# A deferred queue for the row-sum additions on VectorE, a running sum kept by block, and two token chunks that share the last weights

## The chip, the cores and the metric

The kernel runs on the 8 cores of one Trainium2 chip, one batch row to a core, with no exchange between cores. The metric is the device time of the slowest core in microseconds, as a median of several runs.

## The reference, cut to what matters

One layer of a hybrid encoder, for 2048 prompt tokens and 64 sample tokens of each batch row. x feeds three gated branches, whose outputs are merged and projected.

```python
z = x @ w_in                       # q, k, v, f, gates, conv B/C/h, mem q: 14348 columns
logf = log_sigmoid(f + fox_bf); cum = cumsum(logf)
# A) 12 heads x 128, causal; the sample part also reads a cache of 1024
s = q.k * 128**-0.5 + cum[q] - cum[k];  o_fox = softmax(mask(s)) @ v
# B) y = B * conv3(C * h)          1536 channels
# C) 4 heads x 256 over 256 memory tokens
g1, g2, g3 = split(sigmoid(x @ w_merge + b_merge))
m = g1*(o_fox*silu(g_fox) @ w_fox_out) + g2*(... @ w_conv_out) + g3*(... @ w_mem_out)
y = layernorm(alpha * x + m @ w_o)
```

Outputs are y, the new k, v and logf, the conv tails, and the memory's keys and values.

## The kernel before

**Stages on TensorE.** The tokens are held in six blocks of 352 columns (TB), paired into three groups p of 704. Every input projection is a pair of 128-column weight chunks against a group, done as seven block products in place of eight (unit, L666): 56 matmuls of 352 columns, with sums of weights (wsum) and of x (xsum) made by VectorE beforehand, and each result drained through two alternating tiles T. The order is: the first keys, values and queries with the forget logits (p1, stream, drain_f, d2); gates and memory keys (order1); attention, tile by tile, with the remaining query, key and value projections as filler between its matmuls (order2 and class Att); the convolution with the memory attention between (order3); the merge gates (order4, p4f); then the three output projections for each of 16 row pieces j and 3 groups p (the list OU), and last the product with w_o, token chunk by token chunk of 128, with the layer norm.

**Who sets the order.** Every engine runs its instructions in the order in which the program emits them, and waits where an operand isn't there. That order is made by a planner (class Em, L330): a clock that advances by the time of each emitted matmul, a heap of due times, and a ledger fr that holds when each other engine would be free. E.later(us, f) runs f at a due time, E.op and E.dma append an instruction at once, and when(flags, f) runs f as soon as the named flags are set. Nothing is measured while the kernel runs: if a real engine is later than the plan, what stands behind it in its queue is late too. SyncE (SP) carries the plain transfers in such a queue, GpSimd (POOL) those that change the type, beside its arithmetic.

**Names (Res) make the waits.** An instruction waits for the last writer of each name it touches, and a writer also for the readers. In d2 (L944) the scan of block tb writes cumP under one name r_cum; the transfer of that block to cum_scr reads the same name.

**Attention.** There are 60 blocks: for each head the query blocks 0, 1, 4 (the sample), 2, 3. A block below 4 has 4*qb plain key tiles and 4 on the diagonal. A plain tile: scores in PSUM bank 4 or 5, exponential on ScalarE into one of six tiles pt, an addition of pt to the row-sum tile acc on VectorE (g2), and the product with v into bank 6. A diagonal tile first needs a VectorE update of the bank with the running sums cq (d1), then the exponential, the addition (ad) and the product into bank 7. When all additions of a block are in, GpSimd splits acc into hi and lo (hl), TensorE sums them over the partitions, ScalarE makes the reciprocal, and GpSimd multiplies it with the gate tile sg. acc has two buffers. att_kv (L1074) opens the key and value tiles ten pairs into order1; att_init (L1098) opens everything else when order1 is through. open_head (L1127) issues five transposing transfers of a head's values (vt), open_block (L1147) a block's loads of q, cq and sg.

**Weight sums.** In unit, the last of three groups sets the flags wsf right after the matmuls that read a sum tile, and the next pair's sums are emitted then.

**Output projections.** load_a (L1667) loads one branch u for one group p from a_scr on SP. In p4f the last two merge pairs run group by group, and load_a(0, p) and load_a(1, p) follow groups 0 and 1; four more loads follow at once behind the loop. The gate tiles g (7 buffers) come on SP too, one for each u, p, j. The product tiles tr lie where the tiles T were. A product of 2 x 352 columns takes a pair of banks, four pairs in turn.

**The last product.** w_o comes in 16 pieces of 128 rows: 0 to 7 by load_wob into space of their own, 8 to 15 through the weight ring. Chunk 0 runs piece by piece over four banks, as the pieces land; each later chunk runs bank by bank. At the end SP waits for every transfer counter of the program in turn (emit, L128 to L130).

## Time and profile before

| what | value |
|---|---|
| median of 3 runs | 3241.08 us (3237.96 to 3241.51) |
| the profiled execution | 3237.7 us; its slowest core spans 3235.7 |
| spans of the 8 cores | 3207.5 to 3235.7 us |
| busy, share of the span | TensorE 95%, VectorE 46%, ScalarE 40%, GpSimd 21% |
| chain that ended last | TensorE 84%, DMA 7%, issue 3%, ScalarE 2%, VectorE 2% |

The page is of the slowest core. A busy TensorE is one with matmuls in flight; the granted clock tells whether they run at 2.4 or at 1.2 GHz (1.0 or 0.5). A line number is often a helper's (L156 and L153 are all matmuls, L183 all two-tensor operations), so the tiles' names tell the places apart. An idle time in brackets belongs to the engine in front of the instruction.

### The profile page before, as it was taken

The page shows a single profiled execution, that of the slowest core. Times are in us where ns is not written, and L with a number is a line of the kernel's source. Part 1 is how long each engine was busy: PE and PEld are TensorE (multiplying, and loading weights), DVE is VectorE, ACT ScalarE, POOL GpSimd, SP SyncE. Part 2 cuts the span into 40 slices and gives each one's busy share as a digit, 9 for nine tenths or more (in the row PEclk, how much of TensorE's full clock was granted, in tenths as well). Part 3 has the DMA queues.
Part 4 walks back from the last instruction along what each step waited for, and adds up shares of the span by engine and source line. Part 5 has one row for each costly group of instructions (what it writes and reads, how often), then busy time and mean ns, then how long its engine had stood idle before and what let it go on. Part 6 is the DMA issues. An engine that isn't in the chain of part 4 may idle for free.

```text
span 3235.7 us, 58419 instructions; the slowest of 8 cores (3207.5 to 3235.7 us)
## 1 busy us (share of the span) xinstructions
PE 3081.9 (95%) x19938; PEld 1916.8 (59%) x19938; DVE 1503.2 (46%) x2163; ACT 1281.2 (40%) x2538; POOL 667.3 (21%) x822
## 2 busy tenths in 40 slices
PE   7999878899999998999999999999998899999997
PEld 4566545555555555666666666666665566665443
DVE  2211157778777784545454522222221344443565
ACT  1233376666666675444444444444443000000111
POOL 2001024334444442222222210000000000000233
PEclk8999989999999999999999999999999999999999
DMA  9567747877777855333342344445467766669742
GB/s 151 122 158 160 164 121 142 159 150 147 163 165 147 150 101 123 85 69 86 68 89 65 78 107 139 128 130 131 130 169 218 230 171 174 167 164 219 265 169 92
DMA packets 229850, 458.55 MB, mean 142 GB/s; under 512 B 69660, under 2 KB 123628, under 8 KB 222840
## 3 DMA queue, kind: packets, MB, share of 16 engines
q0 software_dynamic: 59776, 165.88, 30.7%
q1 hardware_dynamic: 169784, 288.93, 28.8%
q8 instruction: 165, 2.70, 0.3%
q14 instruction: 125, 1.02, 0.1%
HBM read 440.00 MB, written 163.08 MB: 186 GB/s over the span
## 4 chain that ended last, share of the span: by engine, by line
PE 84%; DMA 7%; issue 3%; ACT 2%; DVE 2%; SPq 1%; POOL 1%; DVEq 0%; ACTq 0%; POOLq 0%
PE bank L156 63%; PE bank L153 21%; DMA g_scr<-T 2%; DMA xT<-xT 1%; DMA v_scr<-vT_o 1%; DMA vT_o<-T 1%; ACT pt L173 1%; DVE acc L183 1%; DMA ring<-w_o 1%; ACT L173 1%; DMA mv_scr<-mvT_o 1%; DMA q<-q_scr 1%; SPq L1136 1%; DVE bank L191 0%; DMA cum_scr<-cumP 0%
## 5 line engine op out<-in xcount | busy, mean ns | idle before, releaser
L156 PE MATMUL bank<-xT,wsa 128*128 128x352 bf16 x3696 | 661.5, 315 | 18.3 <-DVE wsa L183 17.2
L183 DVE TENSOR_TENSOR T<-bank,es 128x704 f32<-128x704 f32 x237 | 210.5, 888 | 741.1 <-PE bank L156 677.8
L156 PEld LDWEIGHTS bank<-xT,wsa 128*128 128x128 bf16 x3696 | 361.2, 98 | 218.6 <-issue 22.7
L178 ACT ACTIVATE bank<-bank 128x352 f32<-128x352 f32 x711 | 320.6, 451 | 402.7 <-PE bank L156 395.6
L153 PE MATMUL bank<-a,ring 128*128 128x352 bf16 x3072 | 461.8, 314 | 11.3 <-DVE tr L183 11.3
L153 PEld LDWEIGHTS bank<-a,ring 128*128 128x128 bf16 x3072 | 301.7, 98 | 171.4 <-issue 11.7
L156 PE MATMUL bank<-xT,psa 128*128 128x352 bf16 x1968 | 354.8, 316 | 0.0
L156 PE MATMUL bank<-xs,psb 128*128 128x352 bf16 x1824 | 329.0, 315 | 11.1 <-ACT bank L178 11.1
L156 PE MATMUL bank<-xs,wsa 128*128 128x352 bf16 x1848 | 331.7, 314 | 5.7 <-ACT bank L178 5.6
L156 PE MATMUL bank<-xs,psa 128*128 128x352 bf16 x1776 | 319.0, 314 | 9.9 <-ACT bank L178 9.9
L156 PE MATMUL bank<-xT,psb 128*128 128x352 bf16 x1824 | 324.5, 313 | 0.0
L183 DVE TENSOR_TENSOR acc<-acc,pt 128x512 f32<-128x512 f32 (+3 forms) x396 | 269.8, 681 | 84.0 <-ACT pt L173 62.7
L173 ACT ACT_TABLE_LOAD x52 | 66.7, 1283 | 556.7 <-DVE mv L1906 500.9
L156 PEld LDWEIGHTS bank<-xT,psa 128*128 128x128 bf16 x1968 | 191.0, 99 | 110.7 <-issue 8.6
L183 DVE TENSOR_TENSOR tr<-bank,g 128x704 f32<-128x704 f32 x144 | 128.3, 892 | 258.4 <-PE bank L153 223.1
L156 PEld LDWEIGHTS bank<-xs,psb 128*128 128x128 bf16 x1824 | 177.4, 98 | 110.4 <-issue 13.2
L156 PEld LDWEIGHTS bank<-xs,wsa 128*128 128x128 bf16 x1848 | 178.4, 98 | 108.5 <-issue 12.5
L156 PEld LDWEIGHTS bank<-xs,psa 128*128 128x128 bf16 x1776 | 172.8, 98 | 106.8 <-issue 12.9
L156 PEld LDWEIGHTS bank<-xT,psb 128*128 128x128 bf16 x1824 | 177.6, 98 | 96.3 <-issue 0.2
L156 PE MATMUL bank<-q,kT 128*128 128x512 bf16 (+4 forms) x492 | 167.7, 348 | 46.1 <-ACT pt L173 30.3
L173 ACT ACTIVATE pt<-bank,nb 128x512 bf16<-128x512 f32 x288 | 189.1, 686 | 27.5 <-PE bank L156 24.0
L156 PE MATMUL bank<-pt,vb 128*128 128x512 bf16 (+4 forms) x492 | 165.3, 347 | 3.9 <-DVE ab L183 3.9
(171 smaller groups left out, 3338.2 us busy)
## 6 DMA issues: line engine op xcount, KB each, us to landing
g_scr<-T SPq DMA_DIRECT2D x72, 704.0 KB, 4.2
g<-g_scr SPq DMA_DIRECT2D x144, 352.0 KB, 4.5
psb<-w_in POOLq DMA_DIRECT2D x52, 512.0 KB, 8.8
psa<-w_in POOLq DMA_DIRECT2D x50, 512.0 KB, 7.1
x<-xp SPq DMA_DIRECT2D x16, 1024.0 KB, 5.8
y_p<-x SPq DMA_DIRECT2D x16, 1024.0 KB, 3.9
kT_o<-T SPq DMA_DIRECT2D x36, 352.0 KB, 6.9
vT_o<-T SPq DMA_DIRECT2D x36, 352.0 KB, 7.2
```

The source lines that it names most:

```text
L153: return lambda e: e.matmul(out, lhsT=lhsT, rhs=rhs, start=start, stop=stop)
L156: return lambda e: e.matmul(out, lhsT=lhsT, rhs=rhs, start=start, stop=stop, skip_group_check=True)
L173: return lambda e: e.activation(out=out, in_=in_, func=func, **kw)
L178: return e.activation(out=out, in_=in_, func=AF.Copy)
L183: return lambda e: e.tensor_tensor(out=out, in0=in0, in1=in1, op=op)
L1136: E.dma(SP, lambda e: e.dma_start_transpose(out=A.vb[i][:, c0:c1, :], in_=v_scr[h][:, c0 * 128:c1 * 128]), [r_vs[h], r_vz], [A.r_v[i][g]], ...
```

## The change

- **An addition queue.** Em gets a queue for VectorE (low, pump). The additions into acc and its multiplication with eq are put there; each is emitted when the ledger has VectorE free or when it is 4 us old.
- **Running sum by block.** r_cum becomes a list, one name for each block.
- **Attention's first loads.** The buffers q and cq and their loads (open_ld) move into att_kv; a flag A.init keeps attention tiles back until att_init has run. Head 0's five vt are 12 us apart. Loads of cq, sg and the last step of query blocks 0 and 4 get larger delays.
- **Weight sums.** wsf is set 1.5 us later.
- **Output projections.** Group 1 loads only branch 0 in the loop; five loads follow 3 us behind the loop.
- **The last product.** Chunks 0 and 1 go through the first 14 pieces together, over eight banks, then each bank by bank over the last two. Piece 8 comes early into space of its own and is used first.
- **The end.** Only counters of transfers to outputs are waited for, and only where SP hasn't waited for them yet.

```diff
             if e == SP:
                 for d in self.dmasems:
-                    if d.count > 0:
+                    if d.out and d.count > waited.get(d.sem, 0):
                         engobj.wait_ge(d.sem, d.count)
...
+    def low(self, eng, fn, age=AGE):          # AGE = 4
+        q = self.lowq[eng]
+        q.append((self.cur(), fn))
+        if len(q) == 1:
+            self.pump(eng, age)
+
+    def pump(self, eng, age):
+        q = self.lowq[eng]
+        while q:
+            t = self.cur()
+            if self.fr[eng] > t + 0.02 and t - q[0][0] < age:
+                self.push(min(self.fr[eng], q[0][0] + age), lambda: self.pump(eng, age))
+                return
+            q.popleft()[1]()
...
         if last:
-            pr.wsf[0].set()
+            E.later(1.5, pr.wsf[0].set)
...
-        E.op(DVE, 0.9, SCAN(cumP[:, t0:t0 + np_], logfT[:, t0:t0 + np_], np_, init), [r_lf[tb], r_const, r_cum], [r_cum])
+        E.op(DVE, 0.9, SCAN(cumP[:, t0:t0 + np_], logfT[:, t0:t0 + np_], np_, init), [r_lf[tb], r_const] + r_cum[max(tb - 1, 0):tb], [r_cum[tb]])
...
-            when([vsr] + hf + at, lambda g=g: vt(g))
+            when([vsr] + hf + at, lambda g=g: E.later(12.0 * g if h == 0 else 0.0, lambda: vt(g)))
...
-        when([cqp.cqdone, cqp.eqe] if qb < 4 else [blk(i - 10).cqdone, blk(i - 5).started], lambda: E.later(1.5, ldc))
+        when([cqp.cqdone, cqp.eqe] if qb < 4 else [blk(i - 10).cqdone, blk(i - 5).started], lambda: E.later(4.0, ldc))
...
-        when([p2.fin] + [sgf[h][p] for p in range(3)], lambda: E.later(2.5, ldg))
+        when([p2.fin] + [sgf[h][p] for p in range(3)], lambda: E.later(4.0, ldg))
...
-            when([b.ond, b.allpv, p2.stored], lambda: E.later(2.4 if qb in (0, 4) else 0.0, fin3))
+            when([b.ond, b.allpv, p2.stored], lambda: E.later(4.0 if qb in (0, 4) else 0.0, fin3))
...
-                        E.op(DVE, 0.72, TT(acc[:, :], acc[:, :], p[:, :], ALU.add), [racc, rp], [racc], hit)
+                        E.low(DVE, lambda: E.op(DVE, 0.72, TT(acc[:, :], acc[:, :], p[:, :], ALU.add), [racc, rp], [racc], hit))
...
-                        when([b.eqe], am)
+                        when([b.eqe], lambda: E.low(DVE, am))
...
-                when([b.accm], ad)
+                when([b.accm], lambda: E.low(DVE, ad))
...
             if p < 2:
                 load_a(0, p)
+            if p == 0:
                 load_a(1, p)
...
-    load_a(2, 1)
-    load_a(0, 2)
-    load_a(1, 2)
-    load_a(2, 2)
+    def rest_a():
+        for u, p in ((1, 1), (2, 1), (0, 2), (1, 2), (2, 2)):
+            load_a(u, p)
+    E.later(3.0, rest_a)
...
+    KO = [8] + list(range(8)) + list(range(9, 16))
...
         if tc == 0:
-            for k in range(16):
-                for db in range(4):
-                    kmm(db, k)
-            for db in range(4):
-                post(db)
-        else:
-            for db in range(4):
-                for k in range(16):
-                    kmm(db, k)
-                post(db)
+            for k in KO[:14]:
+                for c in (0, 1):
+                    for db in range(4):
+                        kmm(db, k, hb0[c], 128 * c)
+        for db in range(4):
+            for k in KO[14 if tc < 2 else 0:]:
+                kmm(db, k)
+            post(db)
```

## Rows read from the trace of the kernel before

**Rows 1.** windows: stretch, us, busy (instructions) by engine, clock, DMA share, GB/s
```profile
412.00:1228.00 816.00, 758.60 (x4922) 451.93 (x4920) 605.26 (x1040) 543.07 (x1047) 333.80 (x421) 0.98 0.70 142
...
1290.00:2440.00 1150.00, 1147.59 (x7714) 751.10 (x7712) 416.64 (x525) 523.61 (x1099) 165.35 (x217) 1.00 0.43 105
2440.00:2540.00 100.00, 79.73 (x497) 50.02 (x495) 18.78 (x23) 22.25 (x46) 2.11 (x4) 0.90 0.78 262
...
2960.00:3010.00 50.00, 42.64 (x200) 19.88 (x199) 12.98 (x19) 3.67 (x3) 2.11 (x4) 0.90 0.97 244
```

**Rows 2.** timeline of TensorE: start, us, instruction, [idle before <- who ended it]
```profile
62.25 2.50 PE L156 MATMUL bank<-xT,wsa 128*128 128x352 bf16 x8 [17.16 <-DVE wsa L183]
...
346.17 2.50 PE L156 MATMUL bank<-xs,psa 128*128 128x352 bf16 x8 [9.32 <-ACT bank L178]
...
410.53 0.59 PE L156 MATMUL bank<-q,kT 128*128 128x512 bf16 x1 [12.09 <-DMA q<-q_scr]
...
2495.61 2.10 PE L156 MATMUL bank<-xs,psb 128*128 128x352 bf16 x8 [4.69 <-ACT bank L178]
...
2529.06 16.25 PE L153 MATMUL bank<-a,ring 128*128 128x352 bf16 x93 [11.32 <-DVE tr L183]
...
3009.84 1.89 PE L153 MATMUL bank<-wob,mT 128*128 128x512 bf16 x8
```

**Rows 3.** timeline of VectorE, first 85 us
```profile
58.94 0.94 DVE L888 TENSOR_TENSOR_SCAN cumP<-ones,cumP,logfT 12x352 f32<-12x352 f32 x1 [12.41 <-DMA cum_scr<-cumP]
```

**Rows 4.** one tile, psb, 8 to 10 us: issues, issue to landing
```profile
L165 POOL DMA_DIRECT2D psb<-w_in x2: 642/647/652, 8.5 to 9.0; - x2
...
DMA to landing us min/median/max: 35.0/36.4/37.8
```

**Rows 5.** one tensor, mvT_o, 322 to 322.5 us: the one store's landing
```profile
DMA to landing us min/median/max: 11.0/11.0/11.0
```

**Rows 6.** timeline of SyncE's queue, 296 to 470 us
```profile
325.32 16.52 SPq L1136 DMA_TRANSPOSE vb<-v_scr  x5
```

**Rows 7.** timeline of ScalarE, 318 to 350 us
```profile
345.02 0.47 ACT L173 ACTIVATE T<-bank 128x352 f32<-128x352 f32 x1 [11.15 <-DMA sg_scr<-T]
```

**Rows 8.** groups of VectorE, 412 to 1228: shapes, count, busy, mean ns, idle
```profile
L183 DVE TENSOR_TENSOR acc<-acc,pt 128x512 f32<-128x512 f32 x252 | 203.5, 808 | 52.7 <-ACT pt L173 33.8 <-DVE acc L183 16.8 <-ACT bank L178 0.7
...
L183 DVE TENSOR_TENSOR acc<-acc,eq 128x512 f32<-128x512 f32 x36 | 24.9, 693 | 3.8
```

**Rows 9.** waits of ScalarE, 412 to 1228 us: total, times, longest
```profile
ACT pt L173 <- DVE bank L191: 71.6, 68, 7.3
```

**Rows 10.** chain of work, 412 to 1228 us, shares by line
```profile
by line: PE bank L156 73.3%; issue 7.5%; DMA vT_o<-T 3.1%; ACT pt L173 2.9%; DVE acc L183 2.8%; DVE bank L191 1.8%; ACT L173 1.2%; DMA kT_o<-T 1.1%; ACT acc L173 0.8%; DMA sg<-sg_scr 0.7%; DVE T L183 0.7%; POOL sg L183 0.4%; DVE on L183 0.4
```

**Rows 11.** waits of TensorE, whole run: total, times, longest
```profile
PE bank L156 <- POOL hl L179: 7.5, 2, 5.5
PE bank L153 <- DMA ring<-w_o: 5.4, 4, 2.5
```

**Rows 12.** timeline of VectorE, 2460 to 2545 us
```profile
2528.02 0.89 DVE L183 TENSOR_TENSOR tr<-bank,g 128x704 f32<-128x704 f32 x1 [20.16 <-DMA g_scr<-T]
```

**Rows 13.** one tile, a, 2497 to 2500.5 us: loads, issue to landing
```profile
L165 SPq DMA_DIRECT2D a<-a_scr x4: 376/582/1462, 2497.6 to 2500.1; - x4
...
DMA to landing us min/median/max: 12.1/21.1/26.2
```

**Rows 14.** groups of instructions, whole run
```profile
L153 PE MATMUL bank<-a,ring 128*128 128x352 bf16 x3072 | 461.8, 314 | 11.3 <-DVE tr L183 11.3
```

**Rows 15.** timeline of VectorE, 2965 to 3030 us
```profile
2980.67 0.89 DVE L183 TENSOR_TENSOR tr<-bank,g 128x704 f32<-128x704 f32 x1 [2.68 <-DMA g<-g_scr]
```

**Rows 16.** line of the waits at the end: count, ns, first, last
```profile
L130 SPq EVENT_SEMAPHORE  x142: 17/17/17, 3228.1 to 3235.5; - x142
```

**Rows 17.** one tensor, y_s: its stores, and from issue to landing
```profile
L165 SPq DMA_DIRECT2D y_s<-x x4: 467/488/534, 3222.1 to 3227.5; - x4
...
DMA to landing us min/median/max: 2.2/2.3/2.3
```

98 lines of the change are left out of this document (57 added, 41 removed).

## The prediction

> **What bounds the kernel now.** I read the stretches first. TensorE is the wall: the work is laid out so that it never stops, and every loss is a stretch in which it waits or runs at half clock. Four stretches stand out [rows 1]: the attention with projections as filler (412 to 1228 us: 758.6 of 816 busy, so 57.4 idle), the change from merge gates to output projections (2440 to 2540: 20.3 idle, mean granted clock 0.90), the start of the last product (2960 to 3010: 7.4 idle, 0.90), and single stalls before the attention. Between 1290 and 2440 TensorE is busy for 1147.6 of 1150 us, so nothing is to be had there. Then TensorE's timeline gives the single stalls [rows 2]; for each I looked for who released it, on VectorE, ScalarE or a DMA [rows 3 to 15]. Last comes the tail, where no engine works any more [rows 16, 17].
>
> **The running sum by block.** Today the second scan waits 12.41 us for the small transfer that reads the first scan's result, because both halves of cumP carry one name [rows 3]. Behind that scan in VectorE's queue stand the x sum and the weight sums; TensorE waits 17.16 us for them [rows 2]. With a name for each block the scan goes at once, at about 46.5. The weights that come next had landed by then: last issue 9.0, at most 37.8 to landing, 46.8 [rows 4]. So x sum and weight sum end 12.4 earlier and TensorE starts at 49.9 in place of 62.25. The stall falls from 17.2 to 4.8; eight matmuls took 2.50 us there [rows 2] at half clock, of which I count 1 us as gained. Next late is an SP store: the key and value stores, which today sit behind the second scan's transfer, come 12 us earlier, but into transfer engines still full of loads. A store issued into such a stretch took 11.0 us to land [rows 5], and the tile it frees is wanted again some 15 us after its issue, behind the small writes still queued. I charge 4 (0 to 7). Together 12.4 + 1 - 4 = 9.5 (5 to 14).
>
> **The value transposes of head 0, 12 us apart.** Five transposes hold SP for 16.52 us; the gate stores queue behind them, ScalarE waits 11.15 us for a store to land and TensorE 9.32 [rows 2, 6, 7]. Spaced, one transpose goes first and the store follows some 9 us sooner. If it then lands in the 3 us that it took here (341.9 to 345), the whole stall goes, 9.3 and about 1.5 of half clock. But the engines are full of weight loads: a store issued 3 us before the transposes took 11.0 [rows 5]. Issued at about 332 it would land at 343 and not 345, which gives 2. I take 5 (2 to 11), nearer to the row of the busy engines. The last transpose is now 48 us late in the plan; head 0's later key groups are wanted only behind the end of this stage, so I cost that at nothing. Without that cover one transpose would be waited for, some 3 us.
>
> **First query and running-sum tiles loaded during the gate stage.** Their buffers move to space that is free by then. TensorE stands 12.09 us for the first q [rows 2]; that ends, with about 1.5 of half clock. The six or seven loads pass SP some 100 us earlier, at under 0.5 us each beside a full TensorE. Next late are the first gate tile (sg) and the cached keys, issued as late as now, which landed about when q did. I charge 4, leaving 9.6, say 10 (3 to 14).
>
> **VectorE's additions in a queue of their own.** The planner now emits an addition to a row sum when its ledger has VectorE free, or after 4 us. It removes no instruction: 252 full additions at 808 ns [rows 8] still run. It lets the score updates pass, for which ScalarE's exponentials wait 71.6 us in 68 places [rows 9]. On the chain of the attention stretch the additions hold 2.8% of 816 us, 22.8 us [rows 10]; that is the most that passing can free on the path. The transfers of vT_o, kT_o and sg there (3.1, 1.1 and 0.7%) and the table loads (1.2%) stay. The delay adds a wait as well: the row sum of each block starts up to 4 us later, and TensorE waits for its operands already (hl, 7.5 us in 2 places [rows 11]); 4 us more in four such places would cost 16. So between -16 and +23; I take 14, near the row of the chain, because filler matmuls cover a late row sum as long as the plan sees it. The later release of the summed weights (1.5 us) costs nothing: seven more groups of eight matmuls stand between release and use. Without these it would be 1.5 us a pair. Loads of sums and gates issued 1.5 to 2.5 us later are hidden by the blocks ahead, else they cost as much for each block; I leave them at nothing.
>
> A row speaks to the price of an addition: it takes 808 ns with pt and 693 with eq [rows 8], the longer ones beside GpSimd's multiplications, 29 us in sum over 252. The Trainium skill (SBUF — State Buffer, SBUF: two separate sides) says that VectorE and GpSimd share a port pair, and that an operation which finds it taken waits for the other's whole instruction. The planner's idle VectorE is not an idle port, so by that rule the moved additions could meet GpSimd more often; twice as often would be 29 us of VectorE more in a stretch where it is idle for over 200 us [rows 1], and about 2 us less gain. It changes no term by more than its bounds.
>
> **Order of the loads at the output projections.** Two branch loads per token group go ahead of a gate store today. For the second group one of them moves, so the store lands about 5 us sooner and the stall of 4.69 [rows 2] ends. The one of 11.32 us comes from a product tile whose space still holds the last gate store; VectorE waits 20.16 us for it [rows 12], because it sits behind four loads that landed after 12.1 to 26.2 us [rows 13]. Now the store goes first and five loads follow 3 us later. Clock: a mean of 0.90 over 100 us [rows 1] is 20 us at half, so 10 us of clock lost; most of it fell on idle time, and I count 4 as TensorE's. Against that, the next late thing: the third unit's gate tile queues behind the five loads. Four loads took 28.7 us (first issue 2497.6, last landing 2500.1 + 26.2); the fifth adds about 5, so they end some 36 us after the stage starts and the tile at 37. TensorE needs it when its four pairs of banks are used up: a unit is 64 matmuls at 0.150 [rows 14], 9.6 us, and three units and one group are 32.4. That leaves a stall of 4 to 5. So 4.7 + 11.3 + 4 - 5 = 15 (8 to 20). The stall of the first group, behind two loads, stays.
>
> **Two chunks sweep the last weights.** Now chunk 0 outruns the weights (5.4 us in 4 places [rows 11]). Both chunks together use each weight twice, so that wait goes. But eight banks are needed at once, and banks 4 to 7 are freed by the last two products, the last at 2980.67 + 0.89 [rows 15], held up by gate tiles. TensorE would do 6 of 128 matmuls and then start in earnest at 2981.7: 122 at 0.216 (eight took 1.89 with the tail of the last [rows 2]) are 26.4, so 3008, and about 2 of half clock. Today both chunks are done at 3009.84 [rows 2]. Worth 0 (-4 to +5). The piece loaded early goes in a stage with the queue half free; nothing.
>
> **Fewer waits at the end.** 142 waits, 3228.1 to 3235.5 [rows 16]; the last output, issued at 3227.5, landed 2.3 later [rows 17]. About a dozen waits remain, so the end is at 3230.3 and not 3235.7: 5.4, surely.
>
> **The sum.** 9.5 + 5 + 10 + 14 + 15 + 0 + 5.4 = 58.9. The profiled execution took 3237.7 (span 3235.7 and 2 around it), so 3178.8. The median, 3241.08, lies 3.4 above; I add 1 and say 3180.
>
> **Rivals.** (a) The queue for additions does nothing, since the real engines run us apart from the ledger: 3180 + 14 = 3194. For it: most stalls in the attention end on ScalarE or transfers. Against: 22.8 us on the chain. (b) Stalls move instead of going, since transfers are the limit near each: low bounds of the load terms (5, 2, 3, 8), 5 for the additions, 5.4 at the end, 28 in all, 3210. For it: the busy transfer rows. (c) All goes, freed SP order included: 13, 9, 13, 35, 20, 0, 5.4, so 95, 3143. (d) Slower: the 4 us age ends up on the path. A block's addition, row sum, reciprocal and buffer release are one chain and two buffers alternate; if each of 60 blocks shows more than 0.75 us of it, the other 45 us are eaten; at 2 us it is 120 - 45, so 3313. Against: filler matmuls stand beside every block. (e) The waits named aren't the last ones and nothing changes: 3236.
>
> **How the numbers follow.** Forecast (3165 to 3190) 0.42, (a) 0.20, (b) 0.18, (c) 0.15, (d) 0.03, (e) 0.02. The range 3150 to 3208 leaves out half of (b) and of (c) at the edges, (d) and (e). About 0.2% (6.5 us) can be told from no change: faster 0.95, same 0.02, slower 0.03.
>
> **What would show it.** Right: no VectorE wait on cum_scr; the first q on TensorE without a stall; the exponentials' wait for score updates under 50 us; a new wait on a gate tile some 32 us into the output projections; one on banks 4 to 7 at the last product; the last event 0.5 us behind the last landing. Wrong: attention as long as now (816 us), or a TensorE wait on row sums grown beyond 16 us.

## The result, and the profile of the changed kernel

The changed kernel takes 3223 us where the kernel before took 3240: a ratio of 0.9950 (0.9935 to 0.9966) when first measured and 0.9946 (0.9934 to 0.9959) beside its edits. That is 17 us less, and not the 61 less that I forecast: it lies outside the range (3150 to 3208), 13 us above rival (b) (stalls move, 3210) and 13 below rival (e) (nothing changes, 3236). The sign was right.

In some executions, of any kernel, the cores of one die run at a lower clock, and these are left out of the comparisons below; where only a pair of cores does, the execution is counted, which lifts the ratios of a_neither, a_age0 and a_three_short_age8 most. What differs by a few us is easier to see in the mean span of the cores, so I give that too: over all executions of a kernel, the mean span of the four cores of a die, taken over the dies that lie within 0.5% of its fastest one, with a standard error of 0.6 to 1.3 us. By this the changed kernel is 18.7 us shorter than the one before (3210.7 against 3229.4 on the same chip). Where two kernels ran on different chips, each is set against the kernel before on its own chip. That step is less sure than the standard error says: in two sets of runs on one chip the kernel before itself has mean spans of 3229.4 and 3233.5. Only a_three, a_copies_later and a_short_delays ran in one set with after_again, and the four kernels b_ in one set with each other; between other rows a difference of 4 us or less isn't shown.

First TensorE's timeline of the changed kernel, as in [rows 2]: start, us, instruction, idle before it and who ended it.

```profile
50.28 2.51 PE L158 MATMUL bank<-xT,wsa 128*128 128x352 bf16 x8 [3.80 <-DVE wsa L185]
...
95.86 2.51 PE L158 MATMUL bank<-xs,wsa 128*128 128x352 bf16 x8 [8.88 <-ACT bank L180]
...
331.12 2.51 PE L158 MATMUL bank<-xT,wsa 128*128 128x352 bf16 x8 [4.69 <-DVE T L185]
...
352.62 2.51 PE L158 MATMUL bank<-xs,psa 128*128 128x352 bf16 x8 [5.00 <-ACT bank L180]
...
396.78 0.38 PE L158 MATMUL bank<-q,kT 128*128 128x512 bf16 x1
...
2531.37 13.88 PE L155 MATMUL bank<-a,ring 128*128 128x352 bf16 x74 [13.40 <-DVE tr L185]
```

Line by line against [rows 2]: 17.16 has become 3.80, but 8.88 stands 45 us later where nothing stood; 9.32 has become 4.69 and 5.00; the 12.09 on the first q is gone, and so is the 4.69 at 2495; the 11.32 has become 13.40. The stretches, as in [rows 1] (start and end, length, busy time by engine, clock, share of the transfer engines, GB/s):

```profile
412.00:1228.00 816.00, 764.29 (x4983) 457.03 (x4982) 619.29 (x1032) 544.74 (x1055) 344.45 (x429) 0.99 0.69 144
1290.00:2440.00 1150.00, 1147.14 (x7707) 749.97 (x7706) 416.30 (x522) 522.93 (x1099) 164.88 (x216) 1.00 0.43 106
2440.00:2540.00 100.00, 80.89 (x507) 50.70 (x505) 20.18 (x23) 18.17 (x37) 2.64 (x5) 0.90 0.85 260
2960.00:3010.00 50.00, 40.41 (x173) 17.14 (x172) 11.26 (x17) 3.67 (x3) 0.00 (x0) 0.86 0.95 263
```

In these fixed windows TensorE is busy 5.7 us longer in the attention stretch and 1.2 in the change to the output projections: most of what I forecast for the second one is missing. The attention itself moved: its first tile starts at 392.8 and its last product with v at 1202.0, where these were 408.1 and 1210.7 (mean of the cores). So of 15.3 us gained ahead of it 8.7 are left behind it, and my sign of being wrong, an attention as long as now, holds (802.6 us before and 809.3 now, one execution each).

All kernels in one table. "Mean span" is against the kernel before. The last four columns are TensorE's idle time (single gaps over 0.25 us, summed, mean of the eight cores of one execution): from the start to the transposes of the running sums, in the 120 us ahead of the attention's first tile, from there to its last, and from 30 us before the output projections to 75 after. A second execution of the same code moves the attention's column by up to 5 (the three kernels that share the old attention have 59.7, 64.0 and 65.0; 11 to 13 of each are the wait for the first q, which is nothing in the kernels with early loads), the others by about 1.

| kernel | ratio to before (95%) | mean span | start | ahead | attention | output |
|---|---|---|---|---|---|---|
| before | 1 | 0 | 17.4 | 9.1 | 59.7 | 19.6 |
| b_cum | 1.0006 (0.9997 to 1.0016) | +1.7 | 15.8 | 9.9 | 64.0 | 19.5 |
| b_first_loads | 0.9980 (0.9968 to 0.9991) | -9.9 | 17.3 | 11.4 | 50.3 | 19.9 |
| b_low | 0.9990 (0.9978 to 1.0002) | -5.8 | 17.2 | 10.0 | 59.5 | 20.3 |
| b_load_order | 0.9998 (0.9972 to 1.0024) | -7.4 | 17.3 | 10.2 | 65.0 | 13.4 |
| changed (after_again) | 0.9946 (0.9934 to 0.9959) | -18.7 | 15.5 | 12.4 | 49.2 | 16.9 |
| a_q_store_first | 0.9929 (0.9908 to 0.9950) | -24.0 | 7.2 | 12.5 | 50.8 | 18.5 |
| a_copies_later | 0.9954 (0.9941 to 0.9968) | -19.9 | 15.9 | 14.4 | 49.0 | 16.3 |
| a_vt_together | 0.9950 (0.9937 to 0.9964) | -18.9 | 16.0 | 14.5 | 49.1 | 17.9 |
| a_q_late | 0.9932 (0.9916 to 0.9949) | -22.1 | 15.8 | 8.8 | 51.3 | 17.5 |
| a_neither | 0.9983 (0.9957 to 1.0009) | -18.9 | 15.2 | 9.4 | 50.5 | 17.9 |
| a_age0 | 0.9992 (0.9968 to 1.0017) | -12.5 | 16.1 | 12.6 | 53.9 | 16.5 |
| a_age8 | 0.9926 (0.9911 to 0.9941) | -25.4 | 16.1 | 12.4 | 52.0 | 17.4 |
| a_short_delays | 0.9947 (0.9928 to 0.9965) | -23.4 | 15.1 | 11.2 | 49.5 | 17.1 |
| a_wob_late | 0.9956 (0.9929 to 0.9982) | -21.5 | 16.1 | 11.9 | 48.9 | 14.5 |
| a_gate_first | 0.9940 (0.9916 to 0.9965) | -25.9 | 15.7 | 12.3 | 50.0 | 9.6 |
| a_three | 0.9893 (0.9879 to 0.9907) | -40.2 | 6.6 | 11.8 | 49.9 | 7.4 |
| a_three_short | 0.9876 (0.9861 to 0.9891) | -46.6 | 6.7 | 12.6 | 49.7 | 7.0 |
| a_three_short_age8 | 0.9924 (0.9898 to 0.9949) | -30.3 | 6.0 | 11.8 | 56.4 | 6.1 |

### The profile page after: what moved, and what is told of

Its sections match the earlier page's. It is cut to its first block, busy times and chain, and to the rows that moved or that the text cites. A ratio compares the mean times of both kernels' runs of the same rounds, so it can differ in the third digit from the quotient of the medians.

```text
span 3221.4 us, 58321 instructions; the slowest of 8 cores (3195.5 to 3221.4 us)
## 1 busy us (share of the span) xinstructions
PE 3087.0 (96%) x19938; PEld 1918.3 (60%) x19938; DVE 1521.0 (47%) x2163; ACT 1279.3 (40%) x2540; POOL 673.0 (21%) x822
## 4 chain that ended last, share of the span: by engine, by line
PE 83%; DMA 8%; ACT 3%; issue 3%; DVE 2%; POOL 1%; SPq 0%; DVEq 0%; ACTq 0%; POOLq 0%
PE bank L158 70%; PE bank L155 12%; DMA g<-g_scr 2%; DMA g_scr<-T 1%; DMA q_scr<-T 1%; DVE acc L185 1%; ACT pt L175 1%; DMA v_scr<-vT_o 1%; DMA vT_o<-T 1%; DMA sg_scr<-T 1%; DMA mv_scr<-mvT_o 1%; ACT L175 1%; DVE bank L193 0%; ACT bank L180 0%; DMA mvv<-mv_scr 0%
## 5 line engine op out<-in xcount | busy, mean ns | idle before, releaser
L158 PEld LDWEIGHTS bank<-xT,wsa 128*128 128x128 bf16 x3696 | 360.3, 98 | 207.5 <-issue 11.9
L155 PE MATMUL bank<-a,ring 128*128 128x352 bf16 x3072 | 461.6, 314 | 14.6 <-DVE tr L185 13.4
L155 PEld LDWEIGHTS bank<-a,ring 128*128 128x128 bf16 x3072 | 301.3, 98 | 174.7 <-issue 15.5
L158 PE MATMUL bank<-xs,wsa 128*128 128x352 bf16 x1848 | 334.4, 316 | 16.4 <-ACT bank L180 16.4
L185 DVE TENSOR_TENSOR acc<-acc,pt 128x512 f32<-128x512 f32 (+3 forms) x396 | 279.3, 705 | 75.8 <-ACT pt L175 42.5
L158 PEld LDWEIGHTS bank<-xs,wsa 128*128 128x128 bf16 x1848 | 178.8, 99 | 121.4 <-issue 25.4
```

What stands on the lines that cost most here:

```text
L155: return lambda e: e.matmul(out, lhsT=lhsT, rhs=rhs, start=start, stop=stop)
L158: return lambda e: e.matmul(out, lhsT=lhsT, rhs=rhs, start=start, stop=stop, skip_group_check=True)
L185: return lambda e: e.tensor_tensor(out=out, in0=in0, in1=in1, op=op)
```

## Experiments on the running sum

**b_cum: the kernel before, with a name for each block of the running sum.**

```diff
-    r_cum = Res("cum")
+    r_cum = [Res(f"cum{b}") for b in range(6)]
...
-        E.op(DVE, 0.9, SCAN(...), [r_lf[tb], r_const, r_cum], [r_cum])
+        E.op(DVE, 0.9, SCAN(...), [r_lf[tb], r_const] + r_cum[max(tb - 1, 0):tb], [r_cum[tb]])
```

> The kernel before with one part of the change alone: a name for each block of the running sum. Forecast: 9.5 us less than before (5 to 14), the TensorE stall of 17.2 us at 45 us shrinks to about 4 and the work up to the transposes of the running sums ends 9.5 us sooner. Rival (stalls move): the stall shrinks to 4 us as well, but a new one of 8 to 9 us stands at about 85 us, where ScalarE waits for the tile T of the first query store; that store sits in GpSimd's queue of transfers behind the x loads, which land until 92 us whatever TensorE does. Then the transposes of the running sums come at the same time as before (within 1 us) and the kernel takes the same time, within 2 us.

Measured: no gain (1.0006). TensorE's timeline of b_cum, 40 to 110 us, and ScalarE's, 80 to 110:

```profile
49.38 2.50 PE L156 MATMUL bank<-xT,wsa 128*128 128x352 bf16 x8 [4.48 <-DVE wsa L183]
...
96.42 2.50 PE L156 MATMUL bank<-xs,wsa 128*128 128x352 bf16 x8 [10.56 <-ACT bank L178]
```
```profile
93.88 0.46 ACT L178 ACTIVATE T<-bank 128x352 f32<-128x352 f32 x1 [10.46 <-DMA q_scr<-T]
```

The first stall went as forecast, to 4.48. The 12.7 us gained are then given back, 10.6 as this stall and the rest as half clock behind it: ScalarE needs a tile T whose query store has not landed. The next two lines are the landing of the two query stores, in b_cum and then in the changed kernel (tensor q_scr, stores issued between 55 and 65 us, issue to landing):

```profile
DMA to landing us min/median/max: 35.3/35.4/35.5
```
```profile
DMA to landing us min/median/max: 32.7/32.8/32.9
```

They are issued 12 to 14 us earlier than in the kernel before and land when they always did, at 93: they sit in GpSimd's queue of transfers behind the x loads, issued by 18.4 us, the last of which lands at 92.

**a_q_store_first: the changed kernel, with the last two x blocks loaded behind the first query stores.**

```diff
-    for p in (1, 2):
-        for q in range(4):
-            load_x(2 * p, (q,))
-            load_x(2 * p + 1, (q,))
+    for q in range(4):
+        load_x(2, (q,))
+        load_x(3, (q,))
...
                       lambda i=i: (hit(), E.later(3.0, qf[h + i][p].set)))
+            if h == 0 and p == 0:
+                for q in range(4):
+                    load_x(4, (q,))
+                    load_x(5, (q,))
```

> The changed kernel with GpSimd's loads of the last two x blocks issued behind the first two query stores instead of ahead of them. Theory of the late store (the gain of the running sum was lost because the stores that free T stood behind the x loads): the stall of 8.9 us at 87 us shrinks to under 2, no other takes its place, the transposes of the running sums come some 8 us earlier than in the changed kernel, and the kernel takes 8 us less than it, 24 less than before (ratio 0.9926). Theory of the x stream (the last x blocks themselves are the limit): TensorE waits for them at about 97 us instead, 6 us or more, and the time is within 3 us of the changed kernel (ratio 0.995).

Measured: the same two stores, and TensorE's gaps in 40 to 110 us:

```profile
DMA to landing us min/median/max: 17.2/17.4/17.5
```
```profile
49.58 2.01 PE L158 MATMUL bank<-xT,wsa 128*128 128x352 bf16 x8 [4.01 <-DVE wsa L185]
68.27 0.76 PE L158 MATMUL bank<-xT,wf 128*12 128x352 bf16 x4 [1.30 <-DVE T L185]
```

The stall of 8.9 is gone and none of its size takes its place; the x blocks, which land until 95 now, are not waited for. The transposes of the running sums come 10.5 us earlier (134.2 against 144.7, mean of the cores). The mean span keeps about 5 of them (5.3, across two chips): in the attention, stalls and half clock together are 4.6 longer (65.5 against 60.9). The running sum's gain was real, and the order of two transfers in one queue had hidden it.

## Experiments on the first loads and the value transposes

**b_first_loads: the kernel before, with the spaced transposes and the early first q and running-sum loads** (with the delays of the running-sum and gate loads at their old values).

```diff
-            when([vsr] + hf + at, lambda g=g: vt(g))
+            when([vsr] + hf + at, lambda g=g: E.later(12.0 * g if h == 0 else 0.0, lambda: vt(g)))
...
+        for b in A.blocks:
+            open_ld(b)
```

> The kernel before with the spaced value transposes of head 0 and the first query and running-sum loads issued during the gate stage, nothing else. Forecast: 15 us less (5 and 10, bounds 5 to 25): the stall of 12.1 us on the first q gone, that of 9.3 us at 346 us down to 4. Rival (stalls move): the stall on q goes, about 10 us, but the 9.3 us at 346 stay, split in two of about 5, since the gate store lands some 16 us after its issue behind weight loads and not 3 as before: 8 to 10 us less in all, and 12 us of stalls in the 100 us ahead of the attention.

Measured: 6.5 us less by the ratio, 9.9 by the mean span, as the rival said: no stall on the first q, and ahead of the attention no gain but 2 us more. TensorE's timeline of b_first_loads, 310 to 352 us:

```profile
331.61 2.50 PE L156 MATMUL bank<-xT,wsa 128*128 128x352 bf16 x8 [4.68 <-DVE T L183]
351.32 1.17 PE L156 MATMUL bank<-xs,psa 128*128 128x352 bf16 x5 [3.70 <-ACT bank L178]
```

VectorE waits at the first one for weights (psa, issued at 303.5 and landed at 329.3 in the changed kernel), and ScalarE at the second for a gate store. In the changed kernel that store was issued at 335.0, where I had worked out 332, and this is its landing, and behind it that of the one transposing transfer that stands ahead of it in SyncE's queue, issued at 333.6:

```profile
DMA to landing us min/median/max: 16.4/16.6/16.7
```
```profile
DMA to landing us min/median/max: 17.1/17.1/17.1
```

The store lands 0.75 us behind that transfer. It does so in other traces too, whether one transposing transfer or five stand ahead of the store: 0.67 us behind the last of the five in the kernel before, 0.65 in a_vt_together, 0.66 in a_neither, 0.85 behind the only one in a_q_late.

**a_copies_later: the changed kernel, with head 0's key and value copies 16 us later** (and the transposes 6 apart).

```diff
-        when(kvf[h] + hf, lambda: pload(A.kT[i][:], ...))
+        when(kvf[h] + hf, lambda: E.later(16.0 if h == 0 else 0.0, lambda: pload(A.kT[i][:], ...)))
-        when(kvf[h] + pv_, lambda: E.later(6.0, lambda: pload(v_scr[h][:, 0:NT], ...)))
+        when(kvf[h] + pv_, lambda: E.later(22.0 if h == 0 else 6.0, lambda: pload(v_scr[h][:, 0:NT], ...)))
```

> The changed kernel with the copies of head 0's keys and values (2.2 MB) issued 16 us later, and its five value transposes 6 instead of 12 us apart, so that the weight loads and gate stores of the stage before the attention do not stand behind them. If transfers are the limit at the stalls of 4.7 and 5.0 us (326 and 348 us), both shrink to under 1.5 each and the kernel takes 6 to 10 us less than the changed one. If it was SyncE's order alone, as my step said, they stay at 9 to 10 in all; and if the stall moves, a new one stands at the first products with the values, near 395 us.

Measured: the same time, and the stalls moved. TensorE, 310 to 360 us:

```profile
327.00 1.35 PE L158 MATMUL bank<-xT,wsa 128*128 128x352 bf16 x8 [1.91 <-DVE T L185]
...
359.00 1.33 PE L158 MATMUL bank<-xs,psa 128*128 128x352 bf16 x4 [6.98 <-ACT bank L180]
```

The weights of the first stall land at 323.5 now in place of 329.3, and it is down to 1.9. The gate store, issued at 328.5 and with no transposing transfer ahead of it, lands in 5 us, and the stall of 5.0 behind it is gone. But the next store, issued at 342.9 behind two transposing transfers and beside the copies, takes 14.8, and TensorE waits 7.0 for it. Neither "both shrink" nor "both stay": the wait moved to the next store. Whether the copies hold such a store, or the transposing transfer ahead of it, this run doesn't separate, since the transposes wait for the copies and moved with them.

**a_vt_together, a_q_late and a_neither: the changed kernel without the spacing, without the early loads, without both.**

```diff
-            when([vsr] + hf + at, lambda g=g: E.later(12.0 * g if h == 0 else 0.0, lambda: vt(g)))
+            when([vsr] + hf + at, lambda g=g: vt(g))
```

For the early loads the rings q and cq are made, and open_ld is called, in att_init again:

```diff
         for h in range(H):
             open_head(h)
-        for b in A.blocks:
-            open_ld(b)
...
     def att_init():
         R = A.R
+        A.q = R.ring("q", 3, [128, 512], BF16).items
+        A.cq = R.ring("cq", 3, [128, 512], F32).items
...
+        for b in A.blocks:
+            open_ld(b)
```

> The changed kernel with the five value transposes of head 0 issued together again; the early first loads stay. If the spacing is worth nothing because transfers are the limit there: stalls of 12 us, within 2, in the 120 us ahead of the attention as in the changed kernel, and the same time within 3 us. If the spacing gains what the early loads cost: 17 to 20 us of stalls there and 5 to 8 us more time than the changed kernel. My term was 5 (2 to 11).

> The changed kernel with the first query and running-sum loads issued at the start of the attention again; the spacing stays. Forecast for this part: 10 us more than the changed kernel (3 to 14), the stall of about 12 us on the first q back. If the early loads cost something ahead of the attention, the stalls there shrink from 12 us by what they cost: to 4 if the forecast of the spacing was right and the loads ate it, to 10 or more if the weight loads and copies set it.

> The changed kernel with both the spacing of the value transposes and the early first loads undone. If the two remove the same wait (the first query load stands behind the transposes in SyncE's queue, so that either spaced transposes or earlier loads let it through), the stall of about 12 us on the first q is back in full, where it was 5.8 with the early loads alone undone, and the kernel takes 6 to 10 us more than the changed one (ratio 0.997 to 0.998). If neither is worth anything beside the other parts, it is within 3 us (ratio 0.994 to 0.996).

Measured: by the mean span none of the three is slower. The spacing is worth 2 us of stall ahead of the attention and nothing in the time. Without the early loads the stalls there fall to 8.8, so there they cost 3.6, and the first q is waited for again, but for 2.5 to 5.8 us on the eight cores and not 8.4 to 14.7 as in the kernel before. Without both (2.3 to 5.2) the mean span is the changed kernel's (-18.9 against -18.7); the ratio would make it 4 to 20 us slower, so I go by the mean span and count a small loss as possible. My theory of a_neither, that the transposes hold the first q back, fell. What does differ is in SyncE's queue, first of the kernel before, then of a_neither, each followed by the landing of its three q loads:

```profile
391.34 1.21 SPq L165 DMA_DIRECT2D cq<-cum_scr  x2
392.60 0.57 SPq L165 DMA_DIRECT2D cqs<-cum_scr  x1
393.32 0.54 SPq L165 DMA_DIRECT2D cq<-cum_scr  x1
393.95 1.35 SPq L165 DMA_DIRECT2D q<-q_scr  x3
```
```profile
DMA to landing us min/median/max: 16.1/16.3/16.4
```
```profile
392.86 2.12 SPq L167 DMA_DIRECT2D q<-q_scr  x3
395.13 1.02 SPq L167 DMA_DIRECT2D cq<-cum_scr  x2
396.20 0.53 SPq L167 DMA_DIRECT2D cqs<-cum_scr  x1
396.77 1.32 SPq L167 DMA_DIRECT2D cq<-cum_scr  x1
```
```profile
DMA to landing us min/median/max: 12.6/12.7/13.4
```

The delay of the running-sum loads, 4 us in place of 1.5, puts the three q loads ahead of four broadcasts: they land 12.7 us after issue (median) and not 16.3. I had costed this delay at nothing. In the mean of the cores the first q lands 4.5 us earlier than before (403.4 against 407.9), and TensorE comes to it 3.1 later (400.0 against 396.9); both together are the stall's 7.6 us. That the delay alone does this was not run; it is what these two orders leave.

## Experiments on the queue of additions

**b_low: the kernel before with the queue alone** (with an allowance of 1e-6 for rounding in the comparison with the age).

```diff
+AGE = 4
...
-                        E.op(DVE, 0.72, TT(acc[:, :], acc[:, :], p[:, :], ALU.add), [racc, rp], [racc], hit)
+                        E.low(DVE, lambda: E.op(DVE, 0.72, TT(acc[:, :], acc[:, :], p[:, :], ALU.add), [racc, rp], [racc], hit))
```

> The kernel before with the queue for VectorE's additions alone (age 4 us, the three kinds of additions into the row sums). Forecast: 14 us less than before (-16 to +23), the attention stretch 14 us shorter, the exponentials' wait for score updates falls from 71.6 to under 50 us. Rival (a), the queue does nothing: 0, within 3 us, and that wait stays within 65 to 75 us as in the changed kernel, where it was 67.7. Rival (d): slower, with TensorE's wait for the row sums' operands (hl) grown beyond 16 us.

**a_age0 and a_age8: the changed kernel with an age of 0, which issues each addition at once, and of 8.**

```diff
-AGE = 4
+AGE = 0
```

> The changed kernel with the additions' age set to 0, so that each is issued at once as before: the queue is taken out. Forecast: 14 us more than the changed kernel (bounds -16 to +23 for what the queue gives), ratio about 0.9993. Rival (a), the queue does nothing: within 3 us of the changed kernel (ratio 0.994 to 0.996), and the exponentials' wait for score updates as long as there, 65 to 75 us.

> The changed kernel with an age of 8 us for the additions instead of 4. If the age limits what passing can give, the attention gets shorter by the next part of the 14 us, 3 to 8 us less time. If it costs on the row sums (rival (d)), TensorE's waits for hl grow, 4 us more in each place where they show, and the time is 5 to 20 us longer. If additions hardly ever get to that age, the two kernels take the same time within 3 us.

Measured: the queue gives 5.8 us of mean span alone and 6.2 in the changed kernel (12.5 without it, 18.7 with), 3 and 15 by the ratios, with 4 and 9 to either side. That is neither 14 nor nothing; the 6.2 is across two chips. TensorE's waits for the exponentials pt, 395 to 1225 us (total, times, longest), in the kernel before, in b_low, in a_age0, in the changed kernel, in a_age8:

```profile
PE bank L156 <- ACT pt L173: 37.1, 26, 6.7
```
```profile
PE bank L156 <- ACT pt L173: 25.1, 28, 2.0
```
```profile
PE bank L158 <- ACT pt L175: 38.4, 29, 4.1
```
```profile
PE bank L158 <- ACT pt L175: 31.5, 32, 5.8
```
```profile
PE bank L158 <- ACT pt L175: 36.4, 36, 3.8
```

And ScalarE's wait for score updates, in the last three, where [rows 9] had 71.6:

```profile
ACT pt L175 <- DVE bank L193: 73.2, 76, 4.0
```
```profile
ACT pt L175 <- DVE bank L193: 67.7, 65, 6.4
```
```profile
ACT pt L175 <- DVE bank L193: 52.4, 61, 3.2
```

These lines are of the slowest core; the mean of the eight says which wait the queue moves. TensorE's wait for the exponentials is 35 to 39 us in the five kernels without the queue, 27 to 31 in all twelve with an age of 4, and 36 to 37 in the two with an age of 8. Its wait for the row sums (hl), the one that I feared the age would lengthen, doesn't tell them apart: 6.6 to 10.8 without the queue, 3.6 to 10.5 with an age of 4, 3.1 and 9.0 with 8. ScalarE's wait for score updates falls by 3 (before to b_low, 67.9 to 65.0) and 7 (a_age0 to the changed kernel, 74.8 to 67 and 68), and to 53 and 59 with an age of 8, where TensorE waits for the exponentials as long as without the queue.

Of the 8 us that TensorE waits less for the exponentials, its idle time in the attention keeps little: 47.3 in b_low against 48.5 before (both without the wait for the first q), 48.0 and 49.2 in the changed kernel's two executions against 53.9 in a_age0. So b_low's 5.8 us of mean span don't show in its one trace.

With an age of 8 the changed kernel is 6.7 us shorter against each set's kernel before, but 2.6 as it stands (3208.1 against 3210.7), so no gain is shown. Beside the edits below it costs: a_three_short_age8 is 16.3 us longer than a_three_short (12.3 as it stands), with 7 us more stalls in the attention. The planner lays the whole attention out anew when a constant changes, and that alone may move the time by some us in either direction.

## Experiments on the load order

**b_load_order: the kernel before with the order of the branch loads alone.**

```diff
                 load_a(0, p)
+            if p == 0:
                 load_a(1, p)
...
-    load_a(2, 1)
-    load_a(0, 2)
-    load_a(1, 2)
-    load_a(2, 2)
+    def rest_a():
+        for u, p in ((1, 1), (2, 1), (0, 2), (1, 2), (2, 2)):
+            load_a(u, p)
+    E.later(3.0, rest_a)
```

> The kernel before with the order of the branch loads alone: one load less ahead of the second gate store, five loads 3 us after the stage begins. Forecast: 15 us less (8 to 20): the stall of 4.69 us gone, that of 11.32 replaced by one of 4 to 5, 4 us of clock. Rival (stalls move): the stall of 4.69 goes, but the third to sixth product wait for gate tiles behind five loads that land 40 us after the first of them was issued, 13 us and 1 to 2 more beside it: 0 to 3 us less in all.

**a_wob_late: the changed kernel with the early piece of the last weights issued after the ninth product.**

```diff
-    E.later(40.0, lambda: load_wob(8))
...
+        if n == 8:
+            load_wob(8)
```

> The changed kernel with one thing moved: the piece of the last weights that is loaded early (wob 8, 0.5 MB) is issued after the ninth product instead of among the first branch loads. I costed this load at nothing. If that is right, the stall of 13.4 us stays within 1 us and the time too. If it takes its share of the transfer engines just there, the stall falls by 2 to 3 us, to about 11, as where the order of the loads was changed alone (10.6), and the time by as much (ratio 0.994).

**a_gate_first: the changed kernel with the last token group's loads behind the gate loads of the second to fourth unit.**

```diff
-        for u, p in ((1, 1), (2, 1), (0, 2), (1, 2), (2, 2)):
+        for u, p in ((1, 1), (2, 1)):
             load_a(u, p)
...
             load_g()
+            if 3 * n + u in (1, 2, 3):
+                load_a(3 * n + u - 1, 2)
```

> The changed kernel, with the three branch loads of the last token group moved behind the gate loads of the second to fourth unit; the rest is the same. Theory of the order (the gate tiles are late because five loads stand ahead of them): the stall of 13.4 us and the two of 0.6 us shrink to under 4 in all, and the kernel takes about 10 us less than the changed one, 26 less than before (ratio 0.992). Theory of the amount (the same bytes have to land between 2488 and 2531 us in any order): the wait moves from VectorE's gate tile to TensorE's own wait for a branch tile of the last group, 8 to 13 us there, and the kernel is within 3 us of the changed one (ratio 0.995).

Measured, TensorE's timeline around the stall in the three, in this order:

```profile
2544.19 6.03 PE L153 MATMUL bank<-a,ring 128*128 128x352 bf16 x20 [10.62 <-DVE tr L183]
```
```profile
2531.61 18.67 PE L155 MATMUL bank<-a,ring 128*128 128x352 bf16 x114 [10.84 <-DVE tr L185]
```
```profile
2509.56 3.74 PE L155 MATMUL bank<-a,ring 128*128 128x352 bf16 x24 [0.97 <-DVE mb L185]
2514.02 15.67 PE L155 MATMUL bank<-a,ring 128*128 128x352 bf16 x104 [0.72 <-DMA a<-a_scr]
2533.93 5.42 PE L155 MATMUL bank<-a,ring 128*128 128x352 bf16 x24 [4.23 <-DVE tr L185]
2540.96 9.26 PE L155 MATMUL bank<-a,ring 128*128 128x352 bf16 x61 [1.62 <-DVE tr L185]
```

The order alone gives 7.4 us of mean span: the stall of 4.69 goes and 3 us of half clock, the large one stays at 10.6. In the changed kernel it is 13.4, since the early piece of the last weights (14.0 us from issue at 2486.0 to landing) joins the same transfers; moved away, 10.8 are left; the mean span falls by 2.8, which across two chips isn't shown by itself. With the gate tiles ahead of three of the five loads 7.5 us of stalls are left in this place on that core, half clock there falls from 8.5 to 3.4 us (mean of the cores), and the kernel is 7.2 us shorter by the mean span, 2 by the ratio, whose interval does not exclude 0. So most of the stall was order; the branch tiles themselves, which the other theory put at 8 to 13, are waited for 0.72 us.

## The changed kernel again, the small delays, and the edits together

> The changed kernel once more, beside the edits of it on the same chip, so that these are compared with it and not through the kernel before. Ratio 0.995 (0.9935 to 0.9966) expected; stalls as in its first profile: 8.9 us at 87, 4.7 and 5.0 at 326 and 348, 13.4 at 2518 us.

> The changed kernel with the four delays of the plan at their old values: running-sum tile loads 1.5 instead of 4 us, gate tile loads 2.5 instead of 4, the last step of the short blocks 2.4 instead of 4, summed weights released at once instead of after 1.5. I costed these at nothing: within 3 us of the changed kernel. If they carry the gain of the attention, or cost some of it, the time differs by more than 5 us and the attention stretch by as much.

> The changed kernel with three edits together: last x blocks loaded behind the first query stores, the last token group's branch loads behind gate tiles, the early piece of the last weights later. If the order of transfers was what took the forecast gains back, the edits add up: the stall at 87 us gone (8 to 9 us and 5 of half clock, of which the total has kept 2 to 7 so far), the stall of 13.4 us down to 4 or less and 5 us of half clock gone, in all 14 to 18 us less than the changed kernel (ratio 0.990 to 0.991). If the stalls move on instead, to the attention or into the last products, 5 us or less (ratio 0.9935 to 0.995).

> The changed kernel with the three edits of the order of transfers and the four delays of the plan at their old values. The three edits alone gave a ratio of 0.9893. If the delays cost what the shorter mean span of the cores without them says (some 4 us), the ratio is 0.988; if they cost nothing, it is 0.9885 to 0.990.

> The changed kernel with the three edits of the order of transfers, the four delays at their old values, and an age of 8 us. If the age's gain of some 6 us is its own, the ratio is 0.9855 to 0.987; if it was the plan's chance, 0.987 to 0.989.

```diff
-        when([cqp.cqdone, cqp.eqe] if qb < 4 else [blk(i - 10).cqdone, blk(i - 5).started], lambda: E.later(4.0, ldc))
+        when([cqp.cqdone, cqp.eqe] if qb < 4 else [blk(i - 10).cqdone, blk(i - 5).started], lambda: E.later(1.5, ldc))
...
-        when([p2.fin] + [sgf[h][p] for p in range(3)], lambda: E.later(4.0, ldg))
+        when([p2.fin] + [sgf[h][p] for p in range(3)], lambda: E.later(2.5, ldg))
...
-            when([b.ond, b.allpv, p2.stored], lambda: E.later(4.0 if qb in (0, 4) else 0.0, fin3))
+            when([b.ond, b.allpv, p2.stored], lambda: E.later(2.4 if qb in (0, 4) else 0.0, fin3))
...
-            E.later(1.5, pr.wsf[0].set)
+            pr.wsf[0].set()
```

after_again is the changed kernel once more; the diff is that of a_short_delays (the release of the other two summed weights is changed alike). a_three puts a_q_store_first, a_gate_first and a_wob_late together; a_three_short adds a_short_delays, a_three_short_age8 an age of 8 to that.

The delays are worth nothing by the ratio (0.9947 against 0.9946) and cost 4.7 us by the mean span; beside the other edits 6.4, but 2.3 as it stands (3186.9 against 3189.2). The three edits of the order of transfers give the changed kernel another 17 us by the ratio (0.9893), at the upper end of what was expected, in one set of runs on one chip. a_three_short has the lowest ratio here, 0.9876; its 3206 us are those of a_three. Its stalls at the two places that were edited are 6.7 and 7.0 us where the kernel before had 17.4 and 19.6.

## Why the prediction was wrong, point by point

**The running sum (9.5 forecast, 0 measured).** The end of the wait and the 4 us of stall that remain came as worked out; the second scan waits for nothing:

```profile
46.96 0.94 DVE L907 TENSOR_TENSOR_SCAN cumP<-ones,cumP,logfT 12x352 f32<-12x352 f32 x1
```

The step that failed is the next one, "next late is an SP store", charged with 4. I looked at the key and value stores in SyncE's queue (in the changed kernel one issued at 68.5 landed in 8.6 us) and not at the query stores of the unit between them, which are in GpSimd's. The Trainium skill (DMA: Bandwidth & Descriptors, Issuing engines are not separate DMA queues) says that transfers of all issuing engines run on the same 16 engines and interleave. Two stores issued 8 us apart in two queues, landing after 8.6 and after 33 us, agree with interleaving between queues; within one queue, the same page of the Trainium skill says (Two DMAs through the same engine are not ordered), an engine starts descriptors in order, and the 33 us agree with that too. The return was the whole 12.7 in b_cum and not 4, beyond my bound of 7.

**The value transposes (5 forecast, nothing in the time).** Failed: "Issued at about 332 it would land at 343". It was issued at 335 and took 16.4 us, not 3 or 11 [rows 5]. I had counted SyncE's time for the one transposing transfer that stays ahead of the store, and not its landing: it takes 17.1 us, and in these traces the store lands right behind it, with one ahead as with five. The store that I bounded it by was issued ahead of the transposes. The two landings side by side are what the traces show; that the store waits for the transfer, and not both for the loads and copies of that stretch, was not run. a_copies_later shows that 16 us later copies change which store is late, not how much is waited for in all.

**The first loads (10 forecast).** The stall went, and the size was near beside the kernel before: 9.9 together with the transposes. The step that failed is the cost "at nothing" of the later running-sum loads: with them the first q is waited for 3.6 to 4.3 us (mean of the cores) in place of 11.2 even without the early loads, so these remove little that is left, and they bring 3.6 us of stall ahead. Two parts of one change removed the same wait, as far as the traces tell, and I had counted it for one and left the other out.

**The queue of additions (14 forecast, 6 measured).** The step that failed is the size, "I take 14, near the row of the chain": the chain's 22.8 was an upper bound, and I took more than half of it. The mechanism is there, smaller than told: ScalarE's wait for score updates falls by 3 to 7 us (on the core of [rows 9] to 67.7, not under 50), TensorE's wait for the exponentials by 8 (35.2 to 26.7, 39.1 to 30.3 and 31.0, mean of the cores), and its idle time in the attention by 1 to 5. The cost that I feared, 16 us of wait for the row sums, didn't come. The rule that I weighed there agrees with the trace: the additions with pt take 842 ns now, 848 in the second execution and 802 with an age of 0; the multiplications by eq 703, 692 and 692 (groups of VectorE, 412 to 1228 us, columns as in [rows 8]):

```profile
L185 DVE TENSOR_TENSOR acc<-acc,pt 128x512 f32<-128x512 f32 x250 | 210.5, 842 | 52.2 <-ACT pt L175 32.3 <-DVE acc L185 16.1 <-ACT acc L175 1.2
L185 DVE TENSOR_TENSOR acc<-acc,eq 128x512 f32<-128x512 f32 x36 | 25.3, 703 | 1.2
```
```profile
L185 DVE TENSOR_TENSOR acc<-acc,pt 128x512 f32<-128x512 f32 x250 | 200.6, 802 | 51.2 <-ACT pt L175 32.4 <-DVE acc L185 16.4 <-ACT acc L175 1.2
```

That is 40 ns on 250 additions, 10 us of VectorE; I had allowed up to 29. The additions with no GpSimd instruction beside them take 687 ns, 694 at most, before and now; the others, 150 before and 151 now, take 890 and 948. So they don't meet GpSimd more often, as I thought, but lose more where they do. That the longer ones are those beside GpSimd agrees with the page of the Trainium skill that I named (SBUF — State Buffer, SBUF: two separate sides).

**The load order (15 forecast, 7.4 measured alone).** The new wait on a gate tile came 34 us into the stage, as said (32), by the mechanism said, but with 13.4 us and not 4 to 5. The term that was mis-sized is "Four loads took 28.7 us; the fifth adds about 5": the five took 40.4 from the first issue (2488.5) to the last landing (the one issued last, at 2490.5, took 38.4, so 2528.9).

```profile
L167 SPq DMA_DIRECT2D a<-a_scr x5: 363/437/767, 2488.5 to 2490.5; - x5
...
DMA to landing us min/median/max: 18.8/29.3/38.4
```
```profile
2530.33 1.74 DVE L185 TENSOR_TENSOR tr<-bank,g 128x704 f32<-128x704 f32 x2 [23.00 <-DMA g<-g_scr]
```

Part of the 6.7 us too many is the piece of the last weights: with it moved away the five take 35.7 (2493.2 to 2528.8) and the stall is 2.6 shorter. I had let it go "in a stage with the queue half free": in the 100 us around its start the engines' share is 0.85. A stall that grows with what is behind the last of five loads should have been charged at the upper end of its bounds.

**What was right.** The end: seven waits, the last at 3221.2, and the last store issued at 3218.4 and landed 2.3 to 2.5 later. From TensorE's last matmul to the end are 13.1 us in place of 18.4 (mean of the cores), 5.3 less, 5.4 forecast.

```profile
L132 SPq EVENT_SEMAPHORE  x7: 17/17/17, 3219.0 to 3221.2; - x7
```

And the sweep: the wait for the pieces of w_o is gone, and the wait on banks 4 to 7 stands in its place, 9.6 us in three gaps, where TensorE had 7.4 idle [rows 1]. No net gain was forecast (-4 to +5), and none is seen in these waits; the part was not run alone.

```profile
2962.90 0.59 PE L158 MATMUL bank<-wob,mT 128*128 128x512 bf16 x2 [2.23 <-DVE tr L185]
2967.15 1.01 PE L158 MATMUL bank<-wob,mT 128*128 128x512 bf16 x2 [3.65 <-DVE tr L185]
2971.86 17.02 PE L158 MATMUL bank<-wob,mT 128*128 128x512 bf16 x66 [3.70 <-DVE tr L185]
```

**The sum.** Alone, the four parts give +1.7, -9.9, -5.8 and -7.4 of mean span, with 5.3 at the end 26.7, where the changed kernel has 18.7. The early piece (2.8) and the delays (4.7) would make up for the 8 between, if they add; that was not run, and with 4 us between sets of runs the 8 are uncertain themselves. I gave rival (b) 0.18, because I looked for what bounded each stall and then argued each away by itself. The four terms that rest on when a transfer lands had this one rival in common: where it holds for one it is likely to hold for all, and it should have been the forecast. Even its low bounds (5, 2, 3 and 8) were too high for the running sum and the transposes.

**What stays open.** Why the attention's layout moves the time, by up to 16 us, when a constant of the planner changes; whether the running-sum loads' delay alone removes most of the first q's stall; whether the gate store waits for the transposing transfer ahead of it or both wait for the loads; and why the longer age costs beside the other edits.

## What to carry to other kernels

When a stall ends, ask for each tile that the freed engine writes next which transfer must land first, and follow that transfer's own queue back to what was issued ahead of it: a store behind fourteen loads landed with the loads here, though it was issued 12 to 14 us earlier. The five loads issued together at the change of stage set here when the small tiles behind them landed, so put the small tile that is needed in 30 us ahead of the large one that is needed in 40. And count a wait once: if two parts of a change each let the same transfer through, their gains don't add.

## What the runs showed of the hardware that I had not expected

Two stores of halves of equal tiles, 8 us apart, landed 8.6 us after issue from SyncE's queue and 33 us after from GpSimd's, which had 14 x loads under way: the queue mattered more than the load on the engines, which were fully busy from 40 to 85 us. GpSimd's store is also the smaller one in bytes (it writes bf16, SyncE's f32). And moving eight x loads behind two stores cost nothing: the last of them landed at 95.4 us in place of 92.3, before TensorE came to it.
